# Handling the next sample's key chunks beside this sample's value chunks in a fused decoder-layer kernel

## What was changed

Slots 0 and 1 now hold keys and slots 2 and 3 values (all four hold keys before the first sample and values in the last). The key chunks of sample 0 are scored ahead of the loop. In step b the key chunks of sample b + 1 are transposed and scored between the value chunks of sample b, together with the whole prompt head, all eight of its score blocks over two PSUM banks and two buffers; the page sums of the next sample go there too. The opening is then followed directly by the latents. The latents' weighted sum stands in the middle of the value chunks. The staging of a sample's queries moves from VectorE to GpSimd.

```diff
+def k_slot(s, c):
+    return c % 4 if s == 0 else c % 2
+
+
+def k_fills(s, c):
+    return c // 4 + 1 if s == 0 else 2 + 4 * (s - 1) + c // 2 + 1
+
+
+def v_slot(b, c):
+    return (2 + c) % 4 if b == NB - 1 else 2 + c % 2
+
+
+def v_fills(b, c):
+    return 2 + 4 * (NB - 1) + c // 4 + 1 if b == NB - 1 else 2 + 4 * b + c // 2 + 1
...
-        Pp = [ptF[:, 0:256], ptF[:, 256:512], kTs[:, 0, :], kTs[:, 1, :]]
-        ptp = [ptF[:, 512:768], ptF[:, 768:1024], kTs[:, 2, :], kTs[:, 3, :]]
+        Pp = [latTs[:, 0:512], latTs[:, 512:1024]]
+        ptp = krTb
...
+            def stage(s):
+                if s:
+                    pool.wait_ge(*unit_ready(("pf", 1), s - 1))
+                mask = split(C["qmask"], b=8).unsqueeze(3).broadcast_to([P, 16, 8, NS])
+                rows_s = split(qT, b=32)[:, :, s * NS:s * NS + NS].unsqueeze(2).broadcast_to([P, 16, 8, NS])
+                pool.tensor_tensor(qmat.rearrange("p b (e s) -> p b e s", s=NS), rows_s, mask, ALU.mult).then_inc(sem("qmat"), 1)
+                pool.tensor_copy(split(qa_b, b=NS), qabsT[:, :, s * NS + SEQ:s * NS + SEQ + NS]).then_inc(sem("q_staged"), 1)
...
+            forgets(0)
+            stage(0)
+            for c in range(4, NC + 2):
+                pool.wait_ge(sem("k_blocks"), 2 * (c - 4 + 1))
+                if c < NC:
+                    keys(0, c)
+                else:
+                    keys(1, c - NC)
+            for c in range(2):
+                pool.wait_ge(sem("k_blocks"), 2 * (6 + c + 1))
+                values(0, c)
+            latents(0)
+            forgets(1)
 
             for b in range(NB):
+                if b + 1 < NB:
+                    stage(b + 1)
+                for c in range(NC):
+                    if b < NB - 1:
+                        pool.wait_ge(sem("fox_pv"), NC * b + c + 1)
+                        if c + 2 < NC:
+                            values(b, c + 2)
                         else:
+                            values(b + 1, c + 2 - NC)
+                        pool.wait_ge(sem("k_blocks"), 2 * (NC * (b + 1) + c + 1))
+                        if c + 2 < NC:
+                            keys(b + 1, c + 2)
+                        elif b + 2 < NB:
+                            keys(b + 2, c + 2 - NC)
+                        else:
+                            values(b + 1, 2 + c + 2 - NC)
+                        if c == 4:
+                            latents(b + 1)
+                    elif c + 4 < NC:
+                        pool.wait_ge(sem("fox_pv"), NC * b + c + 1)
+                        values(b, c + 4)
+                if b + 2 < NB:
+                    forgets(b + 2)
...
-                p_exp(0)
-                p_exp(1)
-                pt_copy(0)
-                p_exp(2)
-                pt_copy(1)
-                p_exp(3)
-                pt_copy(2)
-                pt_copy(3)
                 tb = take(("kr", 0))
                 act.activation(krTb[0], tb, ACT.Copy).then_inc(*took(("kr", 0)))
                 lat_copy(0)
@@ -792,14 +845,15 @@
                 lat_copy(4)
                 exps(KIND_F, PF)
                 lat_copy(6)
-                p_exp(4)
-                p_exp(5)
-                pt_copy(4)
-                p_exp(6)
                 exps(KIND_M, PM)
-                p_exp(7)
-                pt_copy(6)
+                p_exp(0)
                 half_copy(("pm", 0), ptM[:, 0:512], "pv_done1")
+                p_exp(1)
+                pt_copy(0)
+                for m in range(1, 8):
+                    if m < 7:
+                        p_exp(m + 1)
+                    pt_copy(m)
...
+            for c in range(NC):
+                k_score(0, c)
+                if c == 1:
+                    later_pages(0)
+                if c == 3:
+                    new_scores(0)
...
-                k_score(0)
-                for nme in ("qr", "fqk", "cv"):
-                    taken(nme)
-                pe.wait_ge(sem("fq"), b + 1)
-                pe.wait_ge(sem("fk_cum"), b + 1)
-                pe.wait_ge(sem("exp1"), 2 * b)
-                p_score(0)
-                p_score(1)
-                k_score(1)
-                later_pages()
-                p_rows(0)
-                k_score(2)
-                p_pv(0)
-                p_score(2)
-                p_rows(1)
-                k_score(3)
-                pe.wait_ge(sem("q_staged"), 6 * b + 6)
-                new_scores()
-                p_pv(1)
-                p_score(3)
-                p_rows(2)
-                k_score(4)
-                p_pv(2)
-                p_rows(3)
-                k_score(5)
-                p_pv(3)
-                pe.wait_ge(sem("lat_in"), 32 * b + 32)
-                kr_rows(0)
-                k_score(6)
-                lat_cols(0)
-                lat_cols(1)
-                k_score(7)
+                given("cv", l, b)
                 pe.wait_ge(sem("suf"), b + 1)
                 for g in range(2):
                     for r in range(CJ):
                         l = mm(split(bank(g), b=P)[:, :, 32 * r:32 * r + 32], C["spread"][:, r * P:(r + 1) * P],
                                sufT[:, 4 * g:4 * g + 4, :], False, True)
                 l.then_inc(sem("fox_all"), 1)
+                pe.wait_ge(sem("lat_in"), 32 * b + 32)
+                kr_rows(0)
+                lat_cols(0)
+                lat_cols(1)
                 lat_cols(2)
...
                 p_parts()
-                p_score(4)
-                p_score(5)
                 taken(("pf", 0))
                 taken(("pf", 1))
                 fox_pv(0)
                 max_rows(KIND_M)
-                p_rows(4)
+                if past:
+                    k_score(b + 1, 0)
                 fox_pv(1)
-                p_pv(4)
-                p_score(6)
-                p_rows(5)
                 max_cols(KIND_M)
+                if past:
+                    k_score(b + 1, 1)
+                    later_pages(b + 1)
...
+                p_score(0)
+                p_score(1)
+                if past:
+                    k_score(b + 1, 2)
                 p_transposes(KIND_M, "pm", PM)
...
+                p_rows(0)
+                fox_pv(3)
+                p_pv(0)
+                p_score(2)
+                p_rows(1)
+                if past:
+                    k_score(b + 1, 3)
+                lat_pv()
+                p_pv(1)
+                p_score(3)
+                p_rows(2)
                 fox_pv(4)
+                if past:
+                    k_score(b + 1, 4)
+                p_pv(2)
+                p_score(4)
+                p_rows(3)
+                fox_pv(5)
+                p_pv(3)
+                p_score(5)
+                p_rows(4)
+                if past:
+                    k_score(b + 1, 5)
+                    new_scores(b + 1)
+                p_pv(4)
+                p_score(6)
+                p_rows(5)
+                fox_pv(6)
+                p_pv(5)
+                p_score(7)
+                p_rows(6)
+                if past:
+                    k_score(b + 1, 6)
                 p_pv(6)
                 p_rows(7)
                 fox_pv(7)
                 for p in range(4):
                     l = mm(O[HQ * p:HQ * p + HQ, 0:P], pnT[0:NS, 0:HQ], vnew[0:NS, p * P:(p + 1) * P], False, True)
                 l.then_inc(sem("pv_done0"), 1)
+                if past:
+                    k_score(b + 1, 7)
                 p_pv(7)
                 pe.wait_ge(sem("osb"), 2 * b + 2)
+                tb = give("of", b)
+                given("of", tr(tb[:, 0:P], Osb[:, 0:P]), b)
+                tb = give("om", b)
+                given("om", mm(tb[:, 0:HQ], Osb[:, P:2 * P], C["mod32"][:, 0:HQ]), b)
...
+            k_blocks(0, 0)
+            page_sums(0)
+            spread_new(0)
+            k_blocks(0, 1)
+            k_blocks(0, 2)
+            later_sums(0)
+            suffix(0)
+            k_blocks(0, 3)
+            k_blocks(0, 4)
+            new_largest(0)
+            for c in range(5, NC):
+                k_blocks(0, c)
+
...
-                k_blocks(0)
-                dve.wait_ge(sem("lf_in"), 16 * b + 16)
-                dve.wait_ge(sem("suf_ps"), b)
-                dve.tensor_reduce(tot, lfb.rearrange("p j h -> p h j"), AX.X, ALU.add).then_inc(sem("tot"), 1)
-                k_blocks(1)
-                p_largest(0)
-                p_largest(1)
-                k_blocks(2)
-                dve.wait_ge(sem("suf_ps"), b + 1)
-                nxt(cp(suf[:, NJ - 1, :], bank(6)[:, 256:256 + H]))
-                nxt(tt(suf[:, NJ - 2, :], suf[:, NJ - 1, :], lfb[:, NJ - 1, :], ALU.add))
-                nxt(tt(suf[:, 0:NJ - 2, :], lfb[:, 1:NJ - 1, :], lfb[:, 2:NJ, :], ALU.add))
-                for d in (2, 4, 8, 16):
-                    nxt(tt(suf[:, 0:NJ - d, :], suf[:, 0:NJ - d, :], suf[:, d:NJ, :], ALU.add))
-                dve.transpose(lfT, suf.rearrange("p a b -> p (a b)")).then_inc(sem("suf"), 1)
-                k_blocks(3)
```

(201 more changed lines are left out.)

164 lines of the change are left out of this document (59 added, 105 removed).

## What the kernel has to compute

```python
def fox_sample(q, k, v, logf, k_past, v_past, logf_past):
    lp = logf_past.astype(jnp.float32)
    suffix = (lax.cumsum(lp, axis=1, reverse=True) - lp).transpose(0, 2, 1)
    cum_new = jnp.cumsum(logf, axis=1).transpose(0, 2, 1)
    s_past = jnp.einsum('bqhd,bkhd->bhqk', q, k_past).astype(jnp.float32) * FOX_SCALE
    s_past = s_past + cum_new[..., :, None] + suffix[..., None, :]
    ...
    p = jax.nn.softmax(jnp.concatenate([s_past, s_new], axis=-1), axis=-1).astype(v.dtype)
    return (jnp.einsum('bhqk,bkhd->bqhd', p[..., :n_past], v_past)
            + jnp.einsum('bhqk,bkhd->bqhd', p[..., n_past:], v))
# mla_sample: the same with a cached latent (128 wide) and a rotary key (32 wide) in place of keys and values
# mla_prompt, fox_prompt: causal attention of the 512 prompt rows, 8 heads each
```

## Where the time went without the edit

| | |
|---|---|
| median of 3 runs | 1361.33 us (1359.93 to 1366.37) |
| profiled execution | 1367.64 us, span 1365.6 us |
| TensorE busy, mean granted clock of the span | 1138.9 us (83%), 0.862 |
| VectorE, ScalarE, GpSimd busy | 571.0, 258.9, 230.7 us |
| DMA | 324.18 MB, 237 GB/s in the mean |
| one step of the loop (552.0 to 627.2 us): DMA | 20.02 MB |
| in that step, TensorE waiting for the key transposes (line 1804) | 6.5 us |
| a key gather, issue to landing | 5.4 / 9.0 / 13.5 us (least, median, most) |

### Profiler output for the unedited kernel

How to read it: one execution, slowest core, us unless ns; L and a number is a source line. 1 busy time by engine, 2 the same in 40 slices (tenths; PEclk the granted TensorE clock), 3 DMA queues, 4 the chain that set the end, 5 groups by cost and what they waited for, 6 DMA issues and landing times. The chain is left out here.

```text
span 1365.6 us, 29445 instructions
## 1 busy us (share of the span) xinstructions
PE 1138.9 (83%) x12777; PEld 787.7 (58%) x12777; DVE 571.0 (42%) x1275; ACT 258.9 (19%) x617; POOL 230.7 (17%) x263
## 2 busy tenths in 40 slices
PE   2788988698889979888888899996369999999980
PEld 0443435456666666656576666455258888777760
DVE  0321013855657484756556574333212222222227
ACT  2120000222121212121221212323011111111112
POOL 2000001113122221213131221000211212111110
PEclk9898988688796969697977969997579999999995
DMA  9544335358768594858486785901549999999925
GB/s 330 208 185 189 119 101 200 145 186 306 268 252 324 199 343 169 348 176 333 175 296 265 251 325 213 292 0 67 184 132 344 320 324 326 330 325 325 336 88 196
DMA packets 130125, 324.18 MB, mean 237 GB/s; under 512 B 21685, under 2 KB 89093, under 8 KB 109410
## 3 DMA queue, kind: packets, MB, share of 16 engines
q0 software_dynamic: 28768, 165.20, 33.0%
q1 hardware_dynamic: 93634, 128.08, 28.0%
q10 hardware_dynamic: 7616, 29.36, 5.8%
HBM read 319.20 MB, written 19.66 MB: 248 GB/s over the span
## 5 line engine op out<-in xcount | busy, mean ns | idle before, releaser
L918 PE MATMUL ps<-region 128*32 128x128 f32 (+9 forms) x11580 | 979.1, 375 | 137.8 <-DVE region L1804 41.9
L918 PEld LDWEIGHTS ps<-region 128*32 128x32 f32 (+2 forms) x11580 | 654.8, 132 | 427.5 <-issue 274.1
L921 PE MATMUL ps<-region 128*128 128x128 f32 (+6 forms) x1197 | 193.1, 293 | 57.7 <-DMA region<-h_rows,region 24.2
L921 PEld LDWEIGHTS ps<-region 128*128 128x128 f32 (+6 forms) x1197 | 142.4, 152 | 117.4 <-issue 86.6
L1804 DVE STREAM_TRANSPOSE region<-region 128x1024 f32<-128x1024 f32 x128 | 151.2, 1219 | 5.4 <-DVE region L1860 5.1
L520 POOL DMA_INDIRECT region<-in_cache_fox_k_dram,region x64 | 60.2, 941 | 313.1 <-PEq L999 165.6
L2092 DVE COPY region<-ps 128x768 f32<-128x768 f32 x32 | 30.6, 958 | 191.4 <-PE ps L921 191.4
L520 POOL DMA_INDIRECT region<-in_cache_fox_v_dram,region x64 | 60.0, 937 | 295.6 <-PE ps L918 197.1
L750 ACT ACTIVATE region<-ps,region 128x128 f32<-128x128 f32 (+3 forms) x64 | 33.8, 528 | 232.9 <-DVE region L1842 158.1
L596 POOL DMA_INDIRECT y_rows<-region x32 | 30.0, 938 | 250.4 <-ACT region L875 195.5
L2101 DVE COPY region<-ps 32x256 f32<-32x256 f32 x96 | 41.0, 427 | 65.4 <-PE ps L918 64.6
(11 more groups left out here) (253 smaller groups left out, 523.8 us busy)
## 6 DMA issues: line engine op xcount, KB each, us to landing
region<-in_w_gate_dram SPq DMA_DIRECT2D x32, 1024.0 KB, 10.6
region<-in_w_up_dram SPq DMA_DIRECT2D x32, 1024.0 KB, 16.1
region<-in_w_down_dram ACTq DMA_DIRECT2D x28, 1024.0 KB, 12.5
region<-in_w_ada_dram SPq DMA_DIRECT2D x12, 2048.0 KB, 14.4
region<-in_w_in_dram SPq DMA_DIRECT2D x3, 2048.0 KB, 11.0
region<-in_x_prompt_dram SPq DMA_DIRECT2D x2, 2048.0 KB, 9.6
region<-in_w_o_dram SPq DMA_DIRECT2D x4, 1024.0 KB, 7.2
region<-in_w_down_dram SPq DMA_DIRECT2D x4, 1024.0 KB, 12.0
```

The source lines that it names most:

```text
L918: return pe.matmul(out, l, r, start=start, stop=stop, skip_group_check=True)
L921: return pe.transpose(out, in_, ident[0:in_.shape[0], 0:in_.shape[0]])
```

## Measured

The kernel now needs 3.1% more time.

The changed kernel takes 1403.3 us (median of 4 runs, 1399.19 to 1410.52), the kernel before 1360.63 us (median of 4 runs, 1359.20 to 1366.37): a ratio of 1.0306, 95% interval 1.0271 to 1.0341. It is slower by 3.1%, and lies outside the range of 1275 to 1352 us. The profiled executions have spans of 1400.3 and 1365.6 us, 34.7 us apart.

A forecast was written before the change was run, and what follows sets the result against it. DMA was taken to bound each step: 53 us transfers and 13 us standstill make 66, with 2 us waits 68, 7 us less than before; seven steps save 49 us, 1361 - 49 = 1312 us, range 1275 to 1352 us.

The forecast's parts named there:

- 13 us of standstill: Opening and latents of each step: DMA idle about 21 us, less 8 us in which the last four fills land.
- 2 us for waits: Each step: allowance for waits between engines, bringing 66 us to 68 us.
- The binding resource: Merged loop: DMA binds, 20.02 MB at 390 GB/s taking 51 to 53 us, plus standstill, 66 us a step.
- TensorE's time: Each step: 65.4 us busy, some 20 us at about half clock, so about 55 us at full clock, below DMA.
- The transposes: Key transposes: 19.5 us of VectorE a step move to the value stretch, where VectorE was only a quarter busy.
- The latents: Opening and latents together: about 21 us a step with nothing consumed while DMA stands still.
- The two ends of the pipeline: First sample's keys without prompt work and last step without keys: give little more or less.
- The strongest case against: Merged stretch: in-order queues, two slots, TensorE at half clock; step 82 us, kernel about 1410 us; slower given 0.11.

## Afterwards

### Why the prediction was wrong

The forecast was 1312 us, from a step of 68 us in place of 75.1: it took DMA as the bound of the merged loop (53 us of transfers and 13 us of standstill), gave TensorE 55 us at full clock, and added 2 us for waits. The kernel took 1403.3 us, and a step 77.1 us. Opening and latents were to take 21 us of a step, which left 47 for the merged stretch of values and next keys; they took 22.9 us, or 24.1 with the first step, and the merged stretch 53.0.

**The main cause.** TensorE was busy through most of both stretches, and merging took away neither its work, nor its waits for VectorE, nor all of its slow clock. In one step of the kernel before, it was busy for 22.8 of the 23.5 us in which the values are multiplied, at full clock; the stretch with the keys held another 30.3 us of it in 37.5 us, at a mean clock of 0.68. Merging gave 44.6 us of TensorE in 52.5 us at 0.84. Its waits for the key transposes were 38.6 us in seven steps before and 42.9 after. Per step the stretch with the keys shrank by 30.6 us, the stretch with the values grew by 29.1 us and the latents by 3.5, so nothing was won to pay for the last step, which made most of the loss: the last sample's values, with the whole prompt head beside them and no keys, took 41.4 us in place of 22.7. Behind the last key maximum the kernel lost 23.4 of its 34.7 us.

**The binding resource: wrong.** The step at fault is "what then binds is the DMA". That DMA was at 0.99 and 1.00 in some windows said that transfers filled the DMA engines, not that another engine waited for them. With each key and value gather cut to a quarter of its bytes, the kernel before kept 1361.95 us against 1362.52 and its key stretch kept 37.5 us. With the same cut the changed kernel had a step of 74.3 us in place of 77.1. So about 2.7 us of the 9 us missed a step, in the merged stretch, are the gathers' bytes. The bound itself was put too low as well: the forecast let DMA stand still only during opening and latents. With half of every prompt head left out, which leaves TensorE less to do, VectorE waited 54.8 us in seven steps for key chunks, and the merged stretch still took 51.7 us with DMA at 0.85 to 0.89, not 47. That the gathers set it in that run is read from these waits.

**TensorE's time: mis-sized.** I turned 65.4 busy us into 55 at full clock and put about 34 into the merged stretch. It was busy there for 44.3 us in the mean of seven steps. Busy time times clock, an estimate, makes that 37.6 us at full clock, so 3.6 of the 10.3 us more were work; the other 6.7 us came from a clock of 0.79 to 0.90, and it stood idle for another 8.7 us, where the sum had 2 us for waits. At full clock and without waits TensorE would have fitted into the 47 us. The sum took full clock for granted as soon as the key stretch was gone.

**The transposes: right in size, wrong in worth.** VectorE's 19.5 us of transposes went where VectorE had room, and it was busy for 34.4 of 52.5 us there. But moving them was worth little, as TensorE's part of the same chunks went along and still waited for them.

**The latents: missed.** Of the latents' transposes, two groups and the rotary keys' had stood between key chunks. They now come after the maximum, and the latents take 16.0 us in place of 13.7 in every step but the first, where they take 24.6. With an opening of 6.9 us the stretch in which nothing is consumed is 22.9 us, not 21. In the first step the latents' gather was issued 17.8 us later than before, and TensorE waited 7.4 us for it.

**The two ends of the pipeline: the term left out.** I wrote that the first keys alone and the last step without keys give little more or less. The first did (4.3 us less). The last step did not: its stretch of values took 18.7 us more, and what follows up to the first expert weights 2.4 us more, beside 2.3 us in the latents. In the kernel before, the first four blocks of a prompt head stood with the key chunks and cost 3.1 us a step there: without them it took 1338.24 us, against 1362.52 with them. In the last step of the changed kernel nothing is left to hide them, and leaving them out shortened it by 7.1 us, from 41.4 to 34.2. The other 11.5 us are for the most part not in the amount of work: with these blocks left out, 399 matmuls were recorded in 34.2 us, and 397 in the 22.7 us of the kernel before. The trace shows TensorE waiting 5.1 us there for ScalarE's copies of the prompt blocks, 0.4 us before, and a clock of 0.84 in place of 1.00. With the gathers cut to a quarter of their bytes this stretch took 41.3 us, so it is not the gathers. That the order of the blocks, which start later now and must wait for two of the PSUM banks, makes these waits is argued from the code and not shown by a run; nor is it shown what part falls to ScalarE, which now makes all eight copies of a prompt head where VectorE had made some.

**The strongest case against: partly what happened.** It named in-order queues, two slots, and the half clock, and gave 82 us a step. The step came to 77.1 us. Small waits of TensorE are in the trace, but the half clock did not come: the merged stretch ran at 0.79 to 0.90, and over the loop (300 to 825 us) the mean clock rose from 0.82 to 0.89. So in the seven steps the change did not lose by a worse clock than before; it gained less from the clock than the forecast took. In the last step the clock did fall, from 1.00 to 0.84.

**What did not explain it alone.** With half of every prompt head left out, the changed kernel took 1417.96 us, more and not less: the merged stretch lost 1.3 us, VectorE's waits for key chunks rose from 13.7 to 54.8 us in seven steps, and the opening took 10.0 to 11.0 us at a clock of 0.50 to 0.56 where it had taken 6.9 at 1.00. With the gathers cut to a quarter the merged stretch lost 2.7 us. Neither prompt head nor gathers alone set its length: as the waits read, two limits, 50.3 us without most of the gathers' bytes and 51.7 us without half of the prompt head, lie close together. In the 50.3 us TensorE had 37.6 us of work at full clock by the same estimate, 4.8 us from the clock and 7.8 us idle. Which order of hand-overs makes that idle time, and whether the clock would rise without it, stays open: no run took it away, and none made both cuts at once.

The Trainium skill, in Perfetto Trace Analysis, Optimization Strategy, says that where the most contended engine changes between regimes, interleaving them may improve performance. Here the engines with room differed, but TensorE was busy in both (30.3 of 37.5 and 22.8 of 23.5 us), and the merged step was 2.0 us longer. The Trainium skill, in the same page, Identifying the Most-Contended Engine, calls the busy time of matmuls a poor measure of how near TensorE is to its limit and names, beside the rate reached, the share of weight loads. By that share the trace agrees on which of three stretches was fullest: loads took 16.25 of 23.50 us (69%) in the value stretch, 23.28 of 37.55 (62%) in the key stretch, and 32.32 of 52.49 (62%) in the merged one.

### What to carry to other kernels

Before two stretches are merged, look at each engine in both: how long it is busy, at which clock, and what it waits for. If one engine has little room in the stretch that is to take the work, expect little, whatever the others have to spare: here 54.1 us became 52.5. A forecast that counts its work at full clock and its waits at nothing needs a reason why both should change. A saturated DMA share does not say that anything waits for the data; a gather with a quarter of its bytes shows what it is worth. And a loop of eight steps that is skewed by one pays for its ends: price the last step, in which the hidden work has lost its cover, as a term of its own.

### What the runs showed of the hardware that was not expected

- The same opening, 6.9 us at a granted clock of 1.00, took 10.4 us at 0.51 when the stretch ahead of it had TensorE busy for only 38.0 of 51.1 us. In all seven steps it took 10.0 to 11.0 us at 0.50 to 0.56. With less work ahead the next stretch was slower by 3.5 us, and the whole kernel took 1417.96 us against 1403.3 with the work in.
- The length of the merged stretch followed the granted clock: 51.1 us at 0.90 and 56.3 us at 0.79, with the same number of matmuls recorded (673) and busy time times clock between 37.4 and 37.8 us.
- Cutting the gathers to a quarter of their bytes brought the median from issue to landing of a key chunk from 8.3 to 3.5 us in the changed kernel, and took only 2.9 us off a step of 77.1.
